# Gather rings of six buffers in place of eight in a hybrid decoder layer with product-key experts

**Trace summary.** How to read it: one execution, slowest core, us unless ns; L and a number is a source line. 1 busy time by engine, 2 the same in 40 slices (tenths; PEclk the granted TensorE clock), 3 DMA queues, 4 the chain that set the end, 5 groups by cost and what they waited for, 6 DMA issues and landing times.

```text
span 3924.3 us, 40038 instructions
## 1 busy us (share of the span) xinstructions
PE 3008.3 (77%) x14004; PEld 1670.0 (43%) x14004; DVE 2342.9 (60%) x5917; ACT 831.9 (21%) x1969; POOL 2214.5 (56%) x2188
## 2 busy tenths in 40 slices
PE   7998778599777798789967768688966665666667
PEld 7987567478533345467743323235510000001111
DVE  3333788566587554577657757456466666666540
ACT  5474401243245201133224301000100000000000
POOL 0000455555466655566556757566777777776775
PEclk9999789799877899899987867798977777777999
DMA  3535799899999999999999999999999999999999
GB/s 139 182 131 199 238 366 410 318 395 411 398 383 363 394 409 391 340 400 411 412 382 375 404 349 395 384 409 412 412 402 409 409 409 407 408 402 377 409 410 350
DMA packets 434609, 1433.14 MB, mean 365 GB/s; under 512 B 50664, under 2 KB 119848, under 8 KB 414040
## 3 DMA queue, kind: packets, MB, share of 16 engines
q0 software_dynamic: 313344, 1140.99, 74.1%
q1 hardware_dynamic: 121064, 289.60, 20.0%
HBM read 1375.43 MB, written 56.16 MB: 365 GB/s over the span
## 4 chain that ended last, share of the span: by engine, by line
PE 34%; DMA 31%; POOL 14%; DVE 8%; issue 7%; ACT 4%; SPq 2%; ACTq 0%; POOLq 0%; DVEq 0%; PEldq 0%
DMA e_v_rows<-in_v,e_expT 21%; PE e_o_ps L2343 7%; POOL e_v_rows L2033 7%; POOL e_u_rows L2023 6%; PE X L1900 5%; DVE e_u_rows L2259 4%; PE X L1865 3%; DMA jb_w<-in_w_big 2%; PE X L925 2%; DMA e_u_rows<-in_u,e_expert 1%; PE X L927 1%; PE X L926 1%; PE X L1882 1%; DMA n_st<-in_state 1%; DVE jb_wl L879 1%
## 5 line engine op out<-in xcount | busy, mean ns | idle before, releaser
L2023 POOL DMA_INDIRECT e_u_rows<-in_u,e_expert x1024 | 1067.6, 1043 | 1013.4 <-DVE e_expert L2176 394.8
L2343 PE MATMUL e_o_ps<-e_v_rows,e_zw 128*32 128x512 f32 x4352 | 1194.6, 747 | 521.6 <-DMA e_v_rows<-in_v,e_expT 508.4
L2033 POOL DMA_INDIRECT e_v_rows<-in_v,e_expT x1088 | 1082.8, 995 | 659.5 <-PE e_o_ps L2343 381.7
L2259 DVE CUSTOM_DVE_ANT_0 e_u_rows<-e_u_rows,X 128x1024 f32<-128x1024 f32 x674 | 818.5, 1215 | 386.5 <-DMA e_u_rows<-in_u,e_expert 256.9
L2343 PEld LDWEIGHTS e_o_ps<-e_v_rows,e_zw 128*32 128x32 f32 x4352 | 200.7, 123 | 1392.9 <-DMA e_v_rows<-in_v,e_expT 1065.4
L2259 DVE CUSTOM_DVE_ANT_0 e_u_rows<-e_u_rows,e_xn 128x1024 f32<-128x1024 f32 x414 | 502.4, 1217 | 138.0 <-DMA e_u_rows<-in_u,e_expert 137.6
L1865 PE MATMUL X<-m_hold,f_ring 128*128 128x384 f32 (+1 forms) x768 | 234.2, 462 | 39.6 <-DMA f_ring<-in_w_feed 33.1
L879 DVE TENSOR_TENSOR jb_wl<-jb_w,jb_wh 128x512 fp32r<-128x512 f32 (+1 forms) x200 | 132.3, 689 | 175.0 <-ACT jb_wh L795 171.1
L1900 PE MATMUL X<-m_hold,f_ring 128*128 128x384 f32 (+1 forms) x768 | 231.3, 455 | 0.7 <-issue 0.7
L925 PE MATMUL X<-jb_xh,jb_wh 128*128 128x384 f32 x544 | 191.1, 351 | 16.4 <-DVE jb_wl L879 16.0
L1865 PEld LDWEIGHTS X<-m_hold,f_ring 128*128 128x128 f32 x768 | 146.1, 194 | 130.7 <-DMA f_ring<-in_w_feed 33.5
(11 more groups left out here) (314 smaller groups left out, 4299.3 us busy)
## 6 DMA issues: line engine op xcount, KB each, us to landing
f_ring<-in_w_feed SPq DMA_DIRECT2D x60, 1024.0 KB, 8.5
jb_w<-in_w_big SPq DMA_DIRECT2D x48, 1024.0 KB, 8.2
ja_w<-in_w_big SPq DMA_DIRECT2D x24, 1024.0 KB, 5.0
a_ring<-in_w_feed SPq DMA_DIRECT2D x20, 1024.0 KB, 6.0
e_v_rows<-in_v,e_expT POOLq DMA_INDIRECT x1088, 10.4
e_u_rows<-in_u,e_expert POOLq DMA_INDIRECT x1024, 10.8
z_feat<-jb_stage SPq DMA_DIRECT2D x64, 192.0 KB, 7.1
e_sc<-scores SPq DMA_DIRECT2D x35, 256.0 KB, 6.5
```

The lines of the kernel that those rows point to most:

```text
L2023: pool.indirect_dma_start(u_ring[:, count % U_RING, :], None, u_dram, bass.IndirectOffsetOnAxis(ap=index, axis=0)).then_inc(u_got[count % ...
L2033: pool.indirect_dma_start(v_ring[:, count % V_RING, :], None, v_dram, bass.IndirectOffsetOnAxis(ap=expT[:, t % 2, n:n + 1], axis=0)).then_ ...
L2259: dve.tensor_tensor_reduce(u_ring[:, count % U_RING, :], u_ring[:, count % U_RING, :], rows, 1.0, 0.0, ALU.mult, ALU.add, dots[:, t % 2, h ...
L2343: last = pe.matmul(o_ps[32 * j:32 * (j + 1), cols], zw[:, part % 2, j, hot_col:hot_col + 32], v_ring[:, (first + j) % V_RING, cols], start ...
```

**Timings so far.**

- time, median of 3 (lowest to highest): 3925.44 us (3922.82 to 3931.14)
- span of the profiled execution, a run of its own: 3924.3 us
- PE, PE weight load, DVE, ACT, POOL busy: 3008.3, 1670.0, 2342.9, 831.9, 2214.5 us
- gathers (software queue): 1140.99 MB, 74.1% of 16 engines' span
- other transfers (hardware queue): 289.60 MB, 20.0%
- mean rate over the span: 365 GB/s

**Computes.**

```python
def block(args):
    xb, ib, gb = args                       # token rows, 8 heads x 16 expert numbers, gates
    ub = jnp.take(u, ib, axis=0)            # 128 rows of u for each token
    act = jax.nn.gelu(jnp.einsum('pd,ped->pe', xb, ub), approximate=False)
    vb = jnp.take(v, ib, axis=0)            # 128 rows of v for each token
    return jnp.einsum('pe,ped->pd', gb * act, vb)
```

**Patch.** The two rings hold six buffers of 4 KB per partition each. Two tiles that nothing reads or writes take the room of the other two buffers, so that every other tile keeps its address.

```diff
-    U_RING, V_RING = 8, 8
+    U_RING, V_RING = 6, 6
...
         u_ring = sb("e_u_rows", [P, U_RING, D])
+        sb("e_u_spare", [P, 2, D])
...
         v_ring = sb("e_v_rows", [P, V_RING, D])
+        sb("e_v_spare", [P, 2, D])
```

**Predicted.** The prediction took the row transfers to bound the kernel where the change acts. It put regular stretches at 0 to 10 us of loss and added 50 us for irregular ones: 3925 + 50 = 3975 us, range 3928 to 4055.

**Outcome.** The edit cost 5.3% of the run time.

With six buffers in each ring the kernel takes 4132.14 us (median of 4 runs, 4124.75 to 4140.28) against 3924.13 us (3922.04 to 3931.14) on the same chip: 1.0534 times as long, 95% interval 1.0518 to 1.055, or 208 us more. The profiled execution spans 4128.5 us, 204 us more than before. Lines 2023, 2033, 2259 and 2343 of the kernel before are now 2025, 2035, 2261 and 2345.

The account below looks back on a forecast made before the run.

Parts of the forecast that it names:

- What bounds the kernel: Where the change acts, the row transfers bind: 410 GB/s in the regular stretch, the highest rate the late stretches show.
- Part of the landing time is queueing that a smaller ring takes away without starving the transfers: For gathers, part of the median 10.4 us from issue to landing is queueing, removable without starving the transfers.
- The regular stretches: Steady u and v gathers: 6.4 us of queued transfer just covers a return path of about 6.1 us; 0 to 10 us lost.
- The irregular stretches: Where other work holds PE and DVE: ring waits of 755 us grow by 250, a fifth of it uncovered, 50 us lost.
- up to 5 us sooner: In the irregular stretches, a queue with four gathers fewer runs dry earlier by up to 4 x 1.24 = 5 us.
- That the loss carries to the end: The bound path carries the 50 us lost in irregular stretches to the kernel's end: 3925 + 50 = 3975 us.
- The other side: Projections' weight loads land sooner behind fewer gathers, freeing PE and DVE: about 3910 us; chance of faster 0.12.

**Why the prediction was right in direction and wrong in size.**

The change cost 208 us, and 50 were forecast. The main cause: with six buffers GpSimd can no longer issue far enough ahead to keep the transfers going while buffers are not given back. With all eight buffers in place, holding GpSimd to six at a time only while the layer's other work runs (the first 640 v gathers) cost 139 us, and only afterwards 69 us: together the whole loss. Two terms of the prediction's sum failed, one for each of these stretches.

**What bounds the kernel: right.** The prediction took the row transfers as the bound. VectorE's busy time stayed (2342.9 to 2347.3 us), the bytes stayed, and the mean rate fell from 365 to 347 GB/s as the time rose.

**Part of the landing time is queueing that a smaller ring takes away without starving the transfers: half right.** The median time to landing of a v gather did fall, from 10.4 to 6.5 us. But the queue was the reserve that bridged the delays.

**The regular stretches, forecast at 0 to 10 us: wrong, 69 us.** These are the gathers after the layer's other work is over. The sum set the five gathers queued behind a group's last v gather, 6.4 us of transfer, against the return path: PE's multiplies that give the group's first buffer back, the issue of the gather that waits for it, and that gather's landing. It made the path 6.1 us, with 4.2 us, the shortest landing in the whole trace, as the landing time. That step failed. In the stretch from 3150 to 3450 us the median landing after the change is 6.0 us. With it the path is 1.9 + 1.24 + 6.0 - 1.28 = 7.9 us, 1.5 us more than the transfers behind it last. Measured from issue to issue, from a group's last v gather to the third of the next, the median over the 256 v gathers from the 641st on is 8.2 us, and six issues fill 7.4 of them. TensorE's clock decided there which groups made GpSimd wait: at a granted clock of 0.5 it took mostly 2.25 us from a group's landing to the waiting issue, and every group made GpSimd wait; at 1.0 it takes 1.38 us, and only one group of seven made it wait. The prediction had one time for PE, 1.9 us, at any clock.

The sum also took u and v gathers as alternating to the end. For the last tile there are two v gathers to a u gather, so that the three v gathers that reach into the next group take 4.5 issues of 1.24 us, 5.6 us, where they took 6 issues, 7.4 us. In the change itself 36 of this stretch's 70 us lie there, 19 in the 256 v gathers ahead of it, and 14 at the last 64 v gathers, which no u gather separates.

That it is the v ring was tested: with the v ring alone at six this stretch lost 72 us, with the u ring alone at six nothing. With both at six and v rows released in twos it lost 20 us, 16 of them at the last 64 v gathers, whose groups are of two in every kernel. For the last tile's u rows the cause is thus in the main the release in fours: all 16 groups released at full clock made GpSimd wait there too, and in twos 31 of the 36 us were gone. For the 19 us ahead of it the release in fours and the lower clock go together, as the release in twos also raised the granted clock, from 0.72 to 0.87.

**The irregular stretches, forecast at 50 us: right mechanism, wrong size, 139 us.** These are the gathers while PE and DVE also have the layer's other work. The prediction let the waits on the rings grow by 8/6, 250 us, and they grew by 253. That is luck: no row gave the factor, and the same rule would give some 125 us for either ring alone, where the waits grew by 100 us with the u ring alone at six and by 212 with the v ring. It then estimated that queued transfers would cover four fifths of the growth, and this step failed: it was the reverse, as over the whole span the time grew by 204 us, about four fifths of the growth of the waits. The estimate had no row behind it, and the change shortened just the queue that was to cover.

One stall shows it. PE is kept for 30 us by query and score products in both kernels, and GpSimd stands for 21 to 23 us. Before, the queue fed the DMA engines for about 14 us of it; after, for 9 us, and 1.73 MB less was moved, 3.3 gathers. The prediction's "up to 5 us sooner" for such a stall was the right size: GpSimd's lag grew by about 4 us there. It is one small step of the 139. Long stalls did not grow in number; waits of 1 to 10 us in this stretch went from 168 (408 us) to 243 (610 us).

**That the loss carries to the end: right in the main.** An issue takes 1.24 us and a transfer 1.28 us, so GpSimd can hardly rebuild a lost lead by issuing faster, and over v gathers taken 32 apart the lag fell only twice, by 8 and by 3 us.

**The other side: did not come.** The weight loads of the projection were to land sooner behind fewer gathers. Their median stayed, 8.2 and 8.3 us.

Both rings count in the first stretch: the u ring alone at six cost 86 us in all, the v ring alone 199 us, both 208. They overlap since GpSimd issues u and v gathers in one order, and either full ring stops both. Fourteen buffers cost 86 or 199 us depending on which ring lost two, so the mere number in flight is not the cause.

What stays open: that delays of PE and DVE by their other work make up the 139 us rests on one stall followed through, on DVE's waits with the u ring alone at six (643 us, 373 before), and on the place of the loss. No run took a stall away, and the stalls were not priced one by one. Part of the 139 us is not such stalls alone: with v rows released in twos 29 of the 137 us in the profiled executions were gone. What the release and what the clock gave in that run was not separated, and the 14 us at the last 64 v gathers were not followed.

The Trainium skill, Perfetto Trace Analysis, section Optimization Strategy, says that the same gap repeating for a stretch on the engine that should be saturated can mean that there is not room enough for the next tile, and names the buffer count. The trace agrees: such a gap of 1.4 to 2.3 us stood before every fourth v gather, four groups in a row from 3022 us on, and with eight buffers 256 v gathers from the 641st on took 675.3 us in place of 694.4.

**What to carry to other kernels.**

Measure a ring by what its consumer gives back at once: a ring of six that is released in fours lets the producer run only two items past a full group. When transfers bind and the producer issues no faster than they move, a queue that looks like useless latency is the reserve against stalls, and time lost to an empty queue is not regained. For a return path take the median landing time of the stretch, at the smaller depth if a run has it, and not the shortest of the whole trace, and the consumer's time at the clock of that stretch; and sum every stretch with its own order of issues, the last tile too.

**What the runs showed of the hardware that was not expected.**

The short ring made TensorE's granted clock matter in a stretch where the transfers bind. Over 256 v gathers with the clock at 0.75 and eight buffers the transfers ran at 408 GB/s; at 0.72 with six buffers, 395 GB/s. With eight buffers and v rows released in twos the clock there was 0.92 and the rate 409 GB/s: with eight buffers the higher clock hardly changed the rate.

Fewer gathers were queued, yet their packets took more time in sum: 72.5% of 4128.5 us is 2993 us, against 74.1% of 3924.3 us, 2908 us, for the same 313,344 packets. Why a packet takes 3% longer with a shorter queue was not settled.

A gather by itself takes much less than the landing times here say, since those are mostly queue: the shortest v gather before landed in 4.2 us, the median in 10.4. The Trainium skill, DMA: Bandwidth & Descriptors, section Anatomy of one DMA, gives about 2.0 us fixed and the bytes at 436 GB/s for a DMA issued from GpSimd; for 524,288 bytes that is an estimate of 3.2 us by that page. The trace's shortest is 1 us longer.
